# Forget weights of the first four heads packed by k-tile, and a new order of the work around the first forget matmuls

## The diff under test

The forget weights of the first four heads are no longer loaded as one block for k-tiles 0 and 1 and four blocks for the rest, but as eight blocks of 256 KB, one for each k-tile, each split on its own ahead of its unit. The two halves of k-tile 0 are rounded on ScalarE straight from x while VectorE makes their float32 form; TensorE does unit 0 for all four heads before unit 1. Token tiles 0, 1 and 4 are now moved by ScalarE instead of VectorE, the fillers around the transposes are fewer, and six new ones stand ahead of the first transpose of x1. The diff, cut to its core:

```diff
@@ streams and units @@
-        HALVED, FIRST_TILES = 1, 2
-        FIRST_COLS = slice(0, FIRST_TILES * P)
-        OTHER_COLS = slice(FIRST_TILES * P, D)
+        HALVED, DIRECT = 1, 2
-        MOVED_BY_ACT = (3, 5, 6, 7)
+        MOVED_BY_ACT = (0, 1, 3, 4, 5, 6, 7)
-        WARM, BETWEEN = 10, 5
+        WARM, BETWEEN = 7, 2
+        IDLE_BANK = 1
-        start_weights = raw[:, START_HEADS, :].rearrange("p (h c) -> p h c", h=START_HEADS)
+        def start_weights(k):
+            return raw[:, k // 2, k % 2 * BANK:(k % 2 + 1) * BANK].rearrange("p (h c) -> p h c", h=START_HEADS)
@@ SyncE: loads @@
-            load_ada(0)
-            load_ada(1)
-            sp.dma_start(raw[:, START_HEADS, :], w_start).then_inc(start_in, 16)
-            for m in range(2, 6):
-                load_ada(m)
-            for h in range(START_HEADS):
-                sp.dma_start(raw[:, h, OTHER_COLS], w_f[h][:, OTHER_COLS]).then_inc(raw_in[h], 16)
-            for m in range(6, STARTS):
-                load_ada(m)
-            sp.wait_ge(first_lo, 1)
+            def load_start(k):
+                sp.dma_start(raw[:, k // 2, k % 2 * BANK:(k % 2 + 1) * BANK], w_start[k]).then_inc(start_in[k], 16)
+            for k in range(3):
+                load_ada(2 * k)
+                load_ada(2 * k + 1)
+                load_start(k)
+            load_start(3)
+            for k in range(3, KD):
+                load_ada(2 * k)
+                load_ada(2 * k + 1)
+                if k < KD - 1:
+                    load_start(k + 1)
@@ ScalarE @@
+            def first_split_hi(k):
+                sa.wait_ge(start_in[k], 16)
+                sa.activation(w_split[:, 0:START_HEADS, 0, k * P:(k + 1) * P], start_weights(k), ACT.Copy).then_inc(first_hi, 1)
+            def round_unit(u):
+                k, cols = UNITS[u]
+                for i in range(cols.stop // P):
+                    sa.wait_ge(*x_free(i))
...
+                sa.activation(hT[:, 0, k, cols], x_raw[:, k, cols], ACT.Identity,
+                              bias=mods[:, SHIFT1, k:k + 1], scale=mods[:, SCALE1, k:k + 1]).then_inc(h_rounded, 1)
-            for i in range(1, NT - 1):
-                square_x(i)
+            square_x(1)
+            square_x(2)
+            move_x(0)
+            square_x(3)
+            move_x(1)
+            square_x(4)
+            square_x(5)
             move_x(3)
-            square_x(NT - 1)
+            square_x(6)
+            square_x(7)
+            move_x(4)
             move_x(5)
+            first_split_hi(0)
+            make_mods(0)
+            round_unit(0)
             move_x(6)
-            first_split_hi()
-            make_mods(0)
-            scale_unit(0)
             move_x(7)
-            scale_unit(1)
+            round_unit(1)
+            first_split_hi(1)
             make_mods(1)
             scale_unit(2)
-            for h in range(3):
-                other_split_hi(h)
+            first_split_hi(2)
             make_mods(2)
-            other_split_hi(3)
             scale_unit(3)
+            first_split_hi(3)
             for k in range(3, KD):
                 make_mods(k)
                 scale_unit(HALVED + k)
+                if k < KD - 1:
+                    first_split_hi(k + 1)
@@ VectorE @@
+            def first_split_lo(k):
+                ve.wait_ge(first_hi, k + 1)
+                ve.tensor_tensor(w_split[:, 0:START_HEADS, 1, k * P:(k + 1) * P], start_weights(k),
+                                 w_split[:, 0:START_HEADS, 0, k * P:(k + 1) * P].bitcast(F32), ALU.subtract).then_inc(first_lo, 1)
+            def begin_unit(u):
...
+                ve.tensor_scalar(h_f32[:, u, 0:cols.stop - cols.start], x_raw[:, k, cols], mods[:, SCALE1, k:k + 1],
+                                 mods[:, SHIFT1, k:k + 1], ALU.mult, ALU.add).then_inc(h_begun, 1)
...
             sum_mods(SHIFT1, 0)
-            first_split_lo()
+            first_split_lo(0)
+            begin_unit(0)
+            split_unit(0)
             sum_mods(SCALE1, 1)
-            split_unit(0)
             sum_mods(SHIFT1, 1)
+            begin_unit(1)
             split_unit(1)
+            first_split_lo(1)
             sum_mods(SCALE1, 2)
+            split_unit(2)
             sum_mods(SHIFT1, 2)
-            split_unit(2)
-            for h in range(3):
-                other_split_lo(h)
-            sum_mods(SCALE1, 3)
-            other_split_lo(3)
-            split_unit(3)
-            sum_mods(SHIFT1, 3)
-            start_bound()
-            for k in range(3, KD):
+            first_split_lo(2)
+            for k in range(2, KD):
                 if k + 1 < KD:
                     sum_mods(SCALE1, k + 1)
                     sum_mods(SHIFT1, k + 1)
                 split_unit(HALVED + k)
+                if k + 1 < KD:
+                    first_split_lo(k + 1)
@@ TensorE @@
                 pe.wait_ge(h_split, u + 1)
+                pe.wait_ge(first_lo, k + 1)
...
-            for h in range(START_HEADS):
-                start_tile(0, h)
-                start_tile(1, h)
-            for u in range(2, len(UNITS)):
+            for u in range(len(UNITS)):
                 for h in range(START_HEADS):
                     start_tile(u, h)
...
+            keep_busy(IDLE_BANK, 6)
             turn_x1(0)
@@ host @@
-        "w_start": np.ascontiguousarray(w_f[0:4, :, 0:2 * P].transpose(1, 0, 2).reshape(P, 8 * P)),
+        "w_start": np.ascontiguousarray(w_f[0:4].reshape(4, P, D_TILES, P).transpose(2, 1, 0, 3).reshape(D_TILES, P, 4 * P)),
```

More of the change, by code:

```diff
@@ L227, in hybrid_layer @@
         h_scaled = sem("h_scaled")
+        h_begun = sem("h_begun")
         h_rounded = sem("h_rounded")
@@ L237, in hybrid_layer @@
         scale_biased = sem("scale_biased")
-        start_in = sem("start_in")
+        start_in = [sem(f"start_in{k}") for k in range(KD)]
         first_hi = sem("first_hi")
@@ L371, in turned_x, with raw_arrived, split_done, scaled @@
             return pair(X_PAIR[i]).rearrange("p (k t) -> p k t", t=P)
-        start_weights = raw[:, START_HEADS, :].rearrange("p (h c) -> p h c", h=START_HEADS)
+        def start_weights(k):
+            return raw[:, k // 2, k % 2 * BANK:(k % 2 + 1) * BANK].rearrange("p (h c) -> p h c", h=START_HEADS)
+        def raw_arrived(i):
+            return raw_in[i % RAW], 16 * (i // RAW + (i % RAW >= START_HEADS))
+        def split_done(item):
+            s = split_at[item]
+            return (first_lo, 2 * s + 2) if s < START_HEADS else (w_lo, s - START_HEADS + 1)
+        def scaled(u):
+            return (h_begun, u + 1) if u < DIRECT else (h_scaled, u - DIRECT + 1)
         def projected(item):
@@ L422, in load_raw @@
                     if before in split_at:
-                        sp.wait_ge(w_lo, split_at[before] + 1)
+                        sp.wait_ge(*split_done(before))
                     else:
@@ L502, in copy_own @@
                 k = UNITS[u][0]
-                pool.wait_ge(h_scaled, u + 1)
+                pool.wait_ge(*scaled(u))
                 for i in range(HALO):
@@ L554, in split_hi @@
                 s, i = split_at[item], at[item]
-                sa.wait_ge(raw_in[i % RAW], 16 * (i // RAW + 1))
+                sa.wait_ge(*raw_arrived(i))
                 if s >= SPLIT:
@@ L593, in move_x @@
                 sa.activation(x_raw[:, :, i * P:(i + 1) * P], turned_x(i), ACT.Copy).then_inc(x_moved_act, 1)
-            def scale_unit(u):
+            def round_unit(u):
                 k, cols = UNITS[u]
-                width = cols.stop - cols.start
                 for i in range(cols.stop // P):
@@ L602, in scale_unit @@
                 sa.wait_ge(scale_made, k + 1)
[L603 to L606, removed]
+                sa.activation(hT[:, 0, k, cols], x_raw[:, k, cols], ACT.Identity,
+                              bias=mods[:, SHIFT1, k:k + 1], scale=mods[:, SCALE1, k:k + 1]).then_inc(h_rounded, 1)
+            def scale_unit(u):
+                k, cols = UNITS[u]
+                sa.wait_ge(shift_made, k + 1)
+                sa.wait_ge(scale_made, k + 1)
+                sa.wait_ge(h_split, u - SCALED + 1)
+                sa.wait_ge(own_copied, sum(own <= u - SCALED for own in own_units))
+                sa.activation(h_f32[:, u % SCALED, :], x_raw[:, k, :], ACT.Identity,
                               bias=mods[:, SHIFT1, k:k + 1], scale=mods[:, SCALE1, k:k + 1]).then_inc(h_scaled, 1)
-                sa.wait_ge(h_scaled, u + 1)
+                sa.wait_ge(*scaled(u))
                 if k >= KD - NT // 2:
                     sa.wait_ge(x_squared, NT)
-                sa.activation(hT[:, 0, k, cols], h_f32[:, u % SCALED, 0:width], ACT.Copy).then_inc(h_rounded, 1)
+                sa.activation(hT[:, 0, k, :], h_f32[:, u % SCALED, :], ACT.Copy).then_inc(h_rounded, 1)
             square_x(0)
@@ L891, in split_lo @@
                 s, i = split_at[item], at[item]
-                ve.wait_ge(w_hi, s + 1)
```

(33 more changed lines are left out.)

## What the kernel has to compute

```python
mod = (cond @ ada_w[i] + ada_b[i])[:, None, :]
sh1, sc1, g1, sh2, sc2, g2 = jnp.split(mod, N_MOD, axis=-1)
h = rmsnorm(x, pre_mix_g[i]) * (1.0 + sc1) + sh1
# in the mixer: 8 heads of 128, x is 1024 tokens x 1024
proj = h @ w_in
q, fz, i, g = jnp.split(proj, [HGRN_FDIM, 2 * HGRN_FDIM, 2 * HGRN_FDIM + D_MODEL], axis=-1)
f = lb + (1.0 - lb) * jax.nn.sigmoid(fz.astype(jnp.float32))
```

## The kernel as it stood

| what | value |
|---|---|
| time, median of 3 runs | 413.18 us (412.12 to 431.75) |
| time of the profiled execution | 411.95 us |
| its span, slowest core | 410.2 us (cores 406.2 to 410.2) |
| TensorE matmul busy | 393.5 us (96%) |
| VectorE, ScalarE, GpSimd busy | 269.2, 157.3, 47.4 us |
| one sum for the modulation on VectorE (128x1024) | 1229 ns mean |
| one 128x512 forget matmul of the first heads | 397 ns mean busy (they overlap) |
| TensorE idle ahead of the first transpose of x1 | 1.39 us |

### Profiler output for the unedited kernel

The page is one execution under the profiler, slowest core; times in us unless marked ns, Lnnn a source line. Parts: engine busy times, 40 slices in busy tenths (PEclk is TensorE's granted clock), DMA queues, the critical chain, the costliest instruction groups (busy, mean ns, idle before and its releaser), DMA issues.

```text
span 410.2 us, 6969 instructions; the slowest of 8 cores (406.2 to 410.2 us)
## 1 busy us (share of the span) xinstructions
PE 393.5 (96%) x2758; PEld 345.6 (84%) x2758; DVE 269.2 (66%) x537; ACT 157.3 (38%) x253; POOL 47.4 (12%) x106
## 2 busy tenths in 40 slices
PE   5888999999999999999999999999899999999994
PEld 2787888888888888899787888999699999999992
DVE  1789961788556498753357652282789777777775
ACT  5678780443215102232100131422475444444442
POOL 1553427000220211000000200000000000000000
PEclk9998999999999999999999999999999999999998
DMA  7999960920678845579201622999359999999901
GB/s 202 316 328 341 295 225 1 273 86 0 205 210 251 264 128 174 166 247 269 90 2 53 198 60 99 284 330 340 130 155 329 333 342 338 305 334 340 338 12 52
DMA packets 24083, 86.60 MB, mean 211 GB/s; under 512 B 2673, under 2 KB 2801, under 8 KB 24050
## 3 DMA queue, kind: packets, MB, share of 16 engines
q1 hardware_dynamic: 19442, 69.37, 52.3%
q0 software_dynamic: 4608, 16.78, 13.0%
HBM read 85.62 MB, written 0.52 MB: 210 GB/s over the span
## 4 chain that ended last, share of the span: by engine, by line
PE 50%; issue 42%; ACT 2%; DMA 2%; DVE 2%; POOL 0%; DVEq 0%; POOLq 0%; SPq 0%; ACTq 0%
PE ps L1318 22%; PE ps L1355 17%; PE ps L1406 4%; PE ps L1293 3%; PE ps L1377 2%; DMA x_sb<-x 1%; DMA ada_raw<-ada 1%; PE ps L1435 1%; PE ps L1309 1%; DVE ada_raw L879 1%; ACT hT L587 1%; PE ps L1423 0%; ACT h_f L606 0%; DVE x_sb L888 0%; ACT L616 0%
## 5 line engine op out<-in xcount | busy, mean ns | idle before, releaser
L1355 PE MATMUL ps<-w_split,hT 128*128 128x512 f32 x384 | 94.0, 396 | 0.0
L1318 PE MATMUL ps<-hT,w_split 128*128 128x512 f32 x384 | 91.0, 397 | 2.4 <-DVE hT L917 2.4
L1318 PEld LDWEIGHTS ps<-hT,w_split 128*128 128x128 f32 x384 | 72.6, 191 | 18.2 <-DVE hT L917 3.0
L1355 PEld LDWEIGHTS ps<-w_split,hT 128*128 128x128 f32 x384 | 70.3, 188 | 14.0
L1611 PEld LDWEIGHTS ps<-h,ffn_w 128*128 128x128 f32 x672 | 78.3, 190 | 1.5
L1611 PE MATMUL ps<-h,ffn_w 128*128 128x130 f32 x672 | 78.5, 275 | 0.0
L879 DVE SCALAR_TENSOR_TENSOR ada_raw<-ada_raw,cond 128x1024 f32<-128x1024 f32 x32 | 38.4, 1222 | 13.2 <-DMA ada_raw<-ada 13.1
L1621 PE MATMUL ps<-wd_split,act_split 128*128 128x512 f32 x132 | 35.4, 407 | 0.0
L546 POOL DMA_DIRECT2D ada_raw<-ada x32 | 17.2, 536 | 132.8 <-DVE ada_raw L879 132.8
L815 ACT ACTIVATE conv<-ps,vec 128x128 f32<-128x128 f32 x42 | 18.7, 455 | 33.1 <-PE ps L1611 33.1
L1406 PE MATMUL ps<-h_own,raw 128*128 128x130 f32 x256 | 30.6, 276 | 0.0
(11 more groups left out here) (181 smaller groups left out, 465.0 us busy)
## 6 DMA issues: line engine op xcount, KB each, us to landing
ffn_w<-w_up SPq DMA_DIRECT2D x44, 512.0 KB, 16.9
ada_raw<-ada POOLq DMA_DIRECT2D x32, 512.0 KB, 5.5
ffn_w<-w_down SPq DMA_DIRECT2D x22, 512.0 KB, 18.1
ada_first<-ada SPq DMA_DIRECT2D x16, 512.0 KB, 11.8
x_sb<-x SPq DMA_DIRECT2D x8, 512.0 KB, 9.5
raw<-w_i SPq DMA_DIRECT2D x8, 512.0 KB, 7.2
raw<-w_q SPq DMA_DIRECT2D x8, 512.0 KB, 4.6
raw<-w_g SPq DMA_DIRECT2D x8, 512.0 KB, 6.7
```

Source lines behind the costliest of these rows:

```text
L1318: last = pe.matmul(ps[:, 2 * F_BANKS[h] + half, :], w_split[:, s, a, k * P:(k + 1) * P], hT[:, b, k, half * BANK:(half + 1) * BANK], start ...
L1355: last = pe.matmul(ps[:, bank, :], hT[:, a, k, tile * P:(tile + 1) * P], w_split[:, s, b, at_k:at_k + HALF * P], start=(k == 0 and m == 0) ...
```

## Measured

New time over old: 0.9906, so faster.

| | before | after |
|---|---|---|
| median time | 412.84 us (6 executions) | 408.68 us (6 executions) |
| profiled execution: time, span | 411.95, 410.2 us | 408.90, 407.1 us |
| spans of the eight cores | 406.2 to 410.2 us | 404.0 to 407.1 us |
| TensorE matmul busy, slowest core | 393.5 us | 391.3 us |
| TensorE's mean granted clock, slowest core | 0.993 | 0.998 |

The ratio is 0.9906, with a 95% interval of 0.9892 to 0.9919: 3.9 us faster, and less than 2%. Ratios, ranges of executions and counts of core records here leave out executions in which some cores were disturbed (such as 429.22 us after and 431.86 us before). The two profiled executions lie 3.05 us apart, less than the ratio gives, so their traces cannot account for all of the 3.9 us.

What follows compares the result with a forecast made beforehand. The prediction took TensorE as hardly ever idle from the first forget matmul on. The stage ending at 72 instead of 76.50 us gave 4.5 us, carried to the end: 408.6 us, 405.8 to 411.8 in 8 cases of 10.

Steps and rivals of the forecast that it cites:

- The main mechanism and its sign: First four heads' 192 forget matmuls: twelve instead of three run before unit 1, the stage ends earlier, 4.5 us gained.
- the pace of the matmuls: Forget matmuls of the first four heads: 0.214 us each, from 74 in about 16 us, so 192 take 41 us.
- the clock loss left after the change: Forget stage of the first four heads: a small clock loss remains, moving its end from near 71 to 72 us.
- the ideal end: Forget stage before the change: 192 matmuls begun at 29.4 would end near 70.5 us.
- the loss of the kernel before: Forget stage before the change: 6 us lost to the wait for unit 1 and the low clock after it.
- The forecast of 72: End of the first four heads' forget stage: 72 us with a small clock loss, against 76.50 before.
- First matmul near 28.2: First forget matmul, unit 0: near 28.2 us, by one ScalarE pass of 0.63 less and a smaller weight split.
- Unit 1 due near 31.5: Second half of k-tile 0: due near 31.5 us, after twelve matmuls (2.6 us) instead of three.
- VectorE paces units 1 and 2 and TensorE leads from k-tile 2 near 40.3: Early forget units: VectorE needs about 4.2 us per k-tile against 5.1 of matmuls; TensorE leads from near 40.3 us.
- The fillers ahead of x1: Before the first transpose of x1: fillers fit a wait of 1.39 us at a clock of 1.00 and bring nothing.
- the stage's gain was carried to the end: After the forget stage: the 4.5 us reach the kernel's end, since no later TensorE wait on a transfer shows.
- The other side: Before units 0, 1, 2: clock falls longer, VectorE lags; stage ends near 78, time 414.5 us; over 2% slower: chance 0.02.

## Afterwards

### Why the prediction was right

I forecast 408.6 us and 408.68 was measured. The main mechanism and its sign held, while the pace of the matmuls and the clock loss left after the change were mis-sized. Times below are of core 7, the slowest core in both profiles. Unit 0 and unit 1 are the two halves of the first k-tile (512 tokens each), the stage is the 192 forget matmuls of the first four heads.

**The main cause.** The new order of the first tiles, unit 0 for all four heads before unit 1, keeps TensorE at work while unit 1 is made. Before, three matmuls were followed by 1.53 us of waiting, and then on three of eight cores by more than 3 us at a granted clock of 0.50; the slowest core was one of them. With the old order put back into the changed kernel the ratio was 0.9990 (0.9973 to 1.0006), the whole gain gone; with the order alone in the kernel before it was 0.9923 (0.9894 to 0.9953), against 0.9906 for the whole change. So the gain needs the order. The rest of the change, which brings the first matmul earlier, adds to it only with the order: the order alone took 410.43 us, the whole change 408.68.

**Where the 3.3 us of the profiled slowest core are.** The stage ended at 73.20 instead of 76.50 us.

| term | before | after | gained |
|---|---|---|---|
| first forget matmul | 29.41 | 28.31 | 1.1 |
| waits after it (from the spacing of the starts) | 1.8 | 1.2 | 0.6 |
| extra time of the matmuls after the wait, against a core at full clock | 1.6 | 0 | 1.6 |

The clock is the largest term here. The first row is the shorter chain: from the end of the second modulation sum to the first forget matmul it is 2.32 us instead of 3.64, while that sum ended 0.2 us later. Fillers put into the old wait, with no unit coming earlier, gave a ratio of 0.9967 (0.9952 to 0.9982), 1.4 us by themselves. The Trainium skill, "TensorE: Matmul & The Clock Gate", section "What's actually happening", says that the array's clock has two states, 1.2 and 2.4 GHz, and is set by how busy TensorE has lately been. The traces agree: 0.50 after the wait, 1.00 where fillers took its place.

**The step that was mis-sized: the pace of the matmuls.** I took 0.214 us for one of 512 columns, from 74 in "about 16 us". The stretch is 16.77 us from start to start (59.73 to 76.50), 0.227 each, and after the change 168 took 38.22 us, 0.2275 each. So 192 need 43.7 us and not 41. That put the ideal end too early, made the loss of the kernel before look like 6 us when it was 3.4 (1.8 of waits and 1.6 of clock), and put the end of the last 144 matmuls at 71, where from 40.4 us on 144 at 0.2275 each end at 73.2. The forecast of 72 had 1 us more in it for a small clock loss; none came (1.00 on all eight cores), and that hid part of the miss. By the same page of the Trainium skill, section "Wait — 56ns, not 53.3ns?", back-to-back matmuls of 512 columns in the fast state are 215.7 ns apart, and 192 would take an estimated 41.4 us. Here the spacing was 227.5 ns at a granted clock of 1.00, with one load of a 128x128 fp32 weight tile for each matmul, and the measurement decides.

**Why the time came out all the same.** I forecast 4.5 us off 413.18 us, the median of three executions. Over six executions the kernel before took 412.84 us, and 3.9 us went by the ratio (3.3 us by the stage in the two profiles; no trace shows where the other 0.6 are). The overrated loss and the higher start nearly cancelled; the closeness to 0.1 us is luck, the range was not.

**Steps that held.** First matmul near 28.2: it came at 28.31. The forecast took 0.63 us off for the ScalarE pass and 0.5 for the smaller weight split; with ScalarE's second pass over units 0 and 1 put back, the time from the modulation sum to the first matmul was 2.85 us, so the pass is worth 0.5 and the rest of the shortening 0.8. Unit 1 due near 31.5: 31.78. VectorE paces units 1 and 2 and TensorE leads from k-tile 2 near 40.3: VectorE had that unit ready at 40.15 us and TensorE, 24 matmuls after 34.98, reached it at 40.4. Two sums, a unit split and a weight split take VectorE 4.1 to 4.2 us for each k-tile from start to start (the durations in the forecast add up to 4.3, but they overlap a little), less than the 5.5 us of 24 matmuls. The fillers ahead of x1: nothing, 3.27 us between the same two starts before and after. And the stage's gain was carried to the end: 333.7 us from the first value matmul to the end of the span before, 333.9 after.

**The other side.** The strongest case against the forecast was that fewer fillers and gaps before units 0, 1 and 2 would bring the clock down for longer. The idle times ahead of units 0, 1 and 2 were 0.68, 0.42 and 0.18 us on the slowest core and no core's clock fell. The fear itself was sound: with everything in the change but the order, the wait grew to 2.51 us, seven of eight cores fell to a clock of 0.50, and the kernel took 412.49 us.

**What stays open.** The packed weights were not put in alone, nor were the fewer fillers and the moves of token tiles by ScalarE; all that is shown of them is that together, without the new order, they gain nothing that the measurement resolves. That the packed weights matter with the new order is argued, not shown: with the order alone six cores waited 0.4 to 1.3 us for k-tile 2's unit, behind splits of four whole heads, and in the changed kernel none did. In a trace without direct rounding the first forget matmul came 0.5 us later behind the modulation sum and the stage was 0.7 us longer, but the time, 410.13 us, ratio 0.9916 (0.9886 to 0.9947), does not tell that from the whole change.

### What to carry to other kernels

Where several accumulations wait for the same inputs, do what the first input allows for all of them before asking for the second. Making one input earlier and leaving the next where it is only lengthens the wait between them. Read such a wait on every core: what it costs is also the clock after it, some cores pay and others don't, and the time is set by one that paid.

### What the runs showed of the hardware

A wait of 1.53 us behind three matmuls, itself behind 0.85 us of idleness, brought the clock down on three of eight cores in one execution; one of 2.51 us behind 0.68 us did so on seven of eight. The fall came at most 0.9 us before and 1.1 us after the moment at which work resumed. The low clock lasted 3 to 4 us, on one core nearly 7. Fourteen filler matmuls in the wait of 1.53 us kept the clock at 1.00 on all eight cores. Which cores fall is not the same each time: 85 of 136 core records of the kernel before have a mean granted clock below 0.995. The Trainium skill, "TensorE: Matmul & The Clock Gate", section "What's actually happening", says that the number of slow matmuls at the start of a kernel differs from run to run; these records show such a difference for a wait inside a kernel.

In the changed kernel TensorE was idle for 0.84 us of the 2 us from 24 us on, with fewer fillers between the transposes, and the clock there stayed at 1.00:

```profile
24.00:26.00 2.00, 1.16 (x11) 1.03 (x10) 1.90 (x4) 0.91 (x2) 0.06 (x1) 1.00 1.03 328
```
